# Seven block products for two chunks' keys and values, pre-norm gain folded into the weights, output weights split late

**Profile.** How to read it: one execution, slowest core, us unless ns; L and a number is a source line. 1 busy time by engine, 2 the same in 40 slices (tenths; PEclk the granted TensorE clock), 3 DMA queues, 4 the chain that set the end, 5 groups by cost and what they waited for, 6 DMA issues and landing times.

```text
span 310.2 us, 4451 instructions; the slowest of 8 cores (307.1 to 310.2 us)
## 1 busy us (share of the span) xinstructions
PE 296.6 (96%) x1471; PEld 247.1 (80%) x1471; DVE 141.1 (45%) x337; ACT 124.2 (40%) x282; POOL 12.2 (4%) x25
## 2 busy tenths in 40 slices
PE   7889798999999999999999999999999999999990
PEld 6669686888888888888888888888888888889880
DVE  2666858837116446263554526344051400234452
ACT  4655779753027526426162514515053100430030
POOL 0000000000001000000000000000000000001100
PEclk9999999999999999999999999999999999999998
DMA  6999877785403533451616132130412510031012
GB/s 136 273 320 307 248 221 214 231 261 176 136 3 115 156 135 93 112 167 38 169 42 199 22 113 85 52 135 2 136 26 112 160 43 2 0 93 42 2 53 84
DMA packets 12118, 38.14 MB, mean 123 GB/s; under 512 B 1600, under 2 KB 2752, under 8 KB 12096
## 3 DMA queue, kind: packets, MB, share of 16 engines
q1 hardware_dynamic: 12096, 37.86, 40.1%
HBM read 36.81 MB, written 1.05 MB: 122 GB/s over the span
## 4 chain that ended last, share of the span: by engine, by line
PE 81%; DMA 10%; SPq 2%; ACT 2%; issue 2%; DVE 2%; DVEq 0%; POOLq 0%; ACTq 0%
PE proj L461 62%; PE proj L642 7%; DMA stage<-w_blocks 7%; PE ps_state L535 4%; DMA stage<-x_turned 3%; PE proj L585 2%; SPq L401 2%; PE ps_pair L553 1%; PE ps_pair L557 1%; PE ps_pair L621 1%; PE ps_pair L624 1%; PE ps_turn L599 1%; PE ps_turn L572 1%; PE ps_turn L513 1%; PE ps_pair L610 1%
## 5 line engine op out<-in xcount | busy, mean ns | idle before, releaser
L461 PE MATMUL proj<-w_sb,x_sb 128*128 128x512 f32 (+1 forms) x960 | 221.4, 388 | 2.0 <-DVE w_sb L898 1.9
L461 PEld LDWEIGHTS proj<-w_sb,x_sb 128*128 128x128 f32 x960 | 174.8, 188 | 38.0 <-issue 3.2
L889 DVE SCALAR_TENSOR_TENSOR x_sb<-stage,gain,x_sb 128x128 fp32r<-128x128 f32 x112 | 31.6, 347 | 25.7 <-ACT x_sb L706 25.2
L776 ACT ACTIVATE kv_sb<-proj,rs 128x512 f32<-128x512 f32 x14 | 9.7, 691 | 79.9 <-PE proj L461 79.9
L706 ACT ACTIVATE x_sb<-stage,gain 128x128 fp32r<-128x128 f32 x112 | 34.4, 393 | 0.1
L898 DVE TENSOR_TENSOR w_sb<-stage,w_sb 128x1024 fp32r<-128x1024 f32 x18 | 21.6, 1223 | 11.8 <-ACT w_sb L722 11.7
L722 ACT CAST w_sb<-stage 128x1024 fp32r<-128x1024 f32 x18 | 18.3, 1053 | 4.8 <-DMA stage<-w_blocks 4.8
L977 DVE TENSOR_TENSOR kv_sb<-proj,kwr 128x512 f32<-128x512 f32 x14 | 9.7, 691 | 20.8 <-PE proj L461 20.4
L439 POOL TENSOR_TENSOR rs<-zs,minus_half 128x1 f32<-128x1 f32 x16 | 8.8, 549 | 232.8 <-DVE zs L918 232.8
L795 ACT ACTIVATE score<-score,ntop 128x129 f32<-128x129 f32 x16 | 6.3, 395 | 28.2 <-DVE ntop L999 28.2
L535 PEld LDWEIGHTS ps_state<-kv_sb 128*128 128x128 f32 x112 | 14.6, 191 | 1.1
(11 more groups left out here) (111 smaller groups left out, 205.9 us busy)
## 6 DMA issues: line engine op xcount, KB each, us to landing
stage<-w_blocks SPq DMA_DIRECT2D x19, 512.0 KB, 5.5
stage<-x_rows SPq DMA_DIRECT2D x17, 512.0 KB, 5.5
stage<-x_turned SPq DMA_DIRECT2D x14, 512.0 KB, 4.8
stage<-w_out_att SPq DMA_DIRECT2D x4, 512.0 KB, 6.1
stage<-w_out_ret SPq DMA_DIRECT2D x4, 512.0 KB, 5.5
stage<-x_turned SPq DMA_DIRECT2D x8, 128.0 KB, 6.9
gates<-w_blocks SPq DMA_DIRECT2D x2, 512.0 KB, 13.4
out<-gates SPq DMA_DIRECT2D x4, 256.0 KB, 2.5
```

The source lines that it names most:

```text
L461: mm = nc.tensor.matmul(bank[:, 0:width], x_sb[:, xn, xp, k, :], w_sb[:, home, wp, k, 0:width], start=(first and k == ks[0] and xp + wp == 0),
L776: nc.scalar.activation(v_sb[:, ci % 2, :], proj[1][:, :], ACT.Copy, scale=rs[:, ci + 2:ci + 3]).then_inc(v_kept, 1)
L889: last = nc.vector.scalar_tensor_tensor(out=x_sb[:, x_home(n), 1, k, :], in0=raw[:, P * k:P * (k + 1)], scalar=gain[:, k:k + 1], in1=x_sb[ ...
```

**Timings so far.**

| | us |
|---|---|
| median of three executions | 310.60 (310.24 to 311.36) |
| profiled execution: span of the slowest core | 310.2 |
| spans of the 8 cores | 307.1 to 310.2 |
| TensorE matmul busy | 296.6 (96%) |
| VectorE busy | 141.1 (45%) |
| ScalarE busy | 124.2 (40%) |
| GpSimd busy | 12.2 (4%) |

**Task.**

```python
h = rms_norm(x, g_pre)
rq, rk, rv, rg, aq, ak, av, ag = split(h @ w_in)     # w_in 1024 x 3328
ret = retention(rq, rk, rv) * silu(rg)               # 4 heads of 128, decayed, per-head norm
att = window_attention(aq, ak, av, sinks) * silu(ag) # 8 heads of 64, window 128, ALiBi
out = concat(ret, att) @ w_out                       # 1024 x 1024
x = x + rms_norm(out, g_post)
```

**Modification.**

- Of the 14 early chunks two stay as they were ("plain"). The other twelve are taken as six pairs (a, b). With rows a and b, and x and the weights halved along the inner dimension (A1, A2, B1, B2; K1, K2 of `rk`, V1, V2 of `rv`), a pair's keys and values come from seven products of half the inner dimension (12 matmuls each) in place of eight: P1 = A1 K1, P2 = A2 K2, P3 = (A2 - S2) V2, P4 = B2 T4, P5 = S1 T1, P6 = S2 T2, P7 = (A1 - B1) T3, where S1 = -(B1 + B2), S2 = B1 + B2 - A1, T1 = K1 - V1, T2 = V2 + T1, T3 = V2 - V1, T4 = K2 - T2. P1, P6, P7 and P4 add up in one PSUM bank, and are read out between them.
- The two chunks have different row norms. A's columns are multiplied by the ratio of the norms, which a matmul of ones with a diagonal (`spread_rho`) spreads over the partitions, once a pair. The scales of the keys take up what is left.
- `g_pre` is multiplied into the weights as they are split, not into x.
- The combined weights T1 to T4 are made on VectorE from 4 MB of additional loads, while the last blocks are projected and in the first chunks.
- The output weights are loaded and split in the last pair and after it, into the slots of combined weights that are no longer wanted; the staging buffers are 3 in place of 4.
- The order of the blocks is now rq, rv, rk in place of rq, rk, rv.

```diff
+PRODUCTS = [("P1", 0)]
+for _s in range(PAIRS):
+    PRODUCTS += [("P5", _s), ("P6", _s), ("P2", _s), ("P7", _s)]
+    PRODUCTS += [("P1", _s + 1)] if _s + 1 < PAIRS else []
+    PRODUCTS += [("P4", _s), ("P3", _s)]
...
-            def chunk_half(ci, half):
-
-                if ci == 0:
-                    pe.wait_ge(*evacuated(len(BANKED) - 2 + half))
-                else:
-
-                    pe.wait_ge((k_kept, v_kept)[half], ci)
-                    if half == 0:
-                        pe.wait_ge(split_lo, nth_split(("x", ci + 2)))
-                project(proj[half], half, x_home(ci + 2), range(KT), SEC, True, True).then_inc(unit_done, 1)
...
+            def spread_rho(s):
+                pe.wait_ge(diag_made, s + 1)
+                if s == 0:
+                    pe.wait_ge(v_kept, 1)
+                else:
+                    pe.wait_ge(a2_scaled, s)
+                if s >= 4:
+                    pe.wait_ge(att_gated, s - 3)
+                nc.tensor.matmul(rho_cols(s), ones, diag[:, :], start=True, stop=True).then_inc(rho_spread, 1)
...
+            def bank_ready(p, s):
+                if p == "P1":
+                    pe.wait_ge(*((ka_kept, s) if s else (k_kept, 1)))
+                elif p == "P5":
+                    pe.wait_ge(*((kb_kept, s) if s else (k_kept, 2)))
+                elif p == "P2":
+                    pe.wait_ge(*((va_kept, s) if s else (v_kept, 2)))
+                elif p == "P6":
+                    pe.wait_ge(p1_scaled, s + 1)
+                elif p == "P7":
+                    pe.wait_ge(p16_kept, s + 1)
+                elif p == "P4":
+                    pe.wait_ge(p167_kept, s + 1)
+                else:
+                    pe.wait_ge(vb_kept, s + 1)
...
+            def right_ready(p):
+                if p in ("P5", "P7"):
+                    pe.wait_ge(t_lo, 2 * HALF_KT - 1)
+                elif p == "P6":
+                    pe.wait_ge(t_lo, 2 * HALF_KT)
+                elif p == "P4":
+                    pe.wait_ge(t4_lo, 2)
+
+            def product(g):
+                p, s = PRODUCTS[g]
+                bank = proj[BANKS[s][{"P5": 1, "P3": 1, "P2": 2}.get(p, 0)]]
+                bank_ready(p, s)
+                if s == 0:
+                    right_ready(p)
+                pe.wait_ge(left_lo, g + 1)
+                for k in range(HALF_KT):
+                    for xp, wp in passes:
+                        mm = nc.tensor.matmul(bank[:, :], left(g, xp)[:, k, :], w_sb[:, RIGHT_SLOT[p], wp, k, :],
+                                              start=(p in ("P1", "P5", "P2") and k == 0 and xp + wp == 0),
+                                              stop=(k == HALF_KT - 1 and xp == 1), skip_group_check=True)
+                mm.then_inc(product_done, 1)
...
+            for s in range(PAIRS):
+
+                product(nth_product("P5", s) - 1)
+                if s >= 1:
+                    pair_state(s - 1)
+                else:
+                    spread_rho(1)
+                if s == PAIRS - 1:
+                    ret_score(0)
+
+                product(nth_product("P6", s) - 1)
+                if s in (3, 5):
+                    turn_mix(1, (s - 3) // 2)
+                if s == PAIRS - 1:
+                    ret_score(1)
+
+                product(nth_product("P2", s) - 1)
+                if s == PAIRS - 1:
+                    ret_score(2)
+
+                product(nth_product("P7", s) - 1)
+                if 1 <= s <= 4:
+                    att_turn(s - 1)
+                if s == PAIRS - 1:
+                    ret_score(3)
+
+                if s + 1 < PAIRS:
+                    product(nth_product("P1", s + 1) - 1)
+                product(nth_product("P4", s) - 1)
+                if s + 2 < PAIRS:
+                    spread_rho(s + 2)
+                if 1 <= s <= 4:
+                    att_sum(s - 1)
+
+                product(nth_product("P3", s) - 1)
+                if s <= 3:
+                    att_score(s)
             project_out(0, 0, 1)
-            kv(N_CHUNKS - 1)
+            pair_state(PAIRS - 1)
             project_out(0, 1, 1)
...
+            def load_t(j):
+                if j == 0:
+                    sp.wait_ge(split_lo, nth_split(("w", 1, 1)))
+                else:
+                    sp.wait_ge(t_lo, 2 * j)
+                sp.dma_start(t_pair, w_pairs[j, :, :]).then_inc(t_pair_in, 16)
+                sp.dma_start(t_late, w_late[j, :, :]).then_inc(t_late_in, 16)
+
+            def load_t4(m):
+                if m == 0:
+                    sp.wait_ge(t_lo, 2 * HALF_KT)
+                else:
+                    sp.wait_ge(t4_lo, m)
+                sp.dma_start(t_pair, w_k_late[m, :, :]).then_inc(t_k_in, 16)
...
+            def t_make(j):
+                k1, v1 = t_pair[:, 0:SEC], t_pair[:, SEC:DM]
+                g1, g2 = gain[:, j:j + 1], gain[:, HALF_KT + j:HALF_KT + j + 1]
+                dve.wait_ge(t_pair_in, 16 * (j + 1))
+                nc.vector.tensor_scalar(v1, v1, g1, None, ALU.mult).then_inc(t_gained, 1)
+                dve.wait_ge(t_gained, j + 1)
+                nc.vector.scalar_tensor_tensor(out=k1, in0=k1, scalar=g1, in1=v1, op0=ALU.mult,
+                                               op1=ALU.subtract).then_inc(t1_made, 1)
+                dve.wait_ge(t_late_in, 16 * (j + 1))
+                nc.vector.scalar_tensor_tensor(out=v1, in0=t_late, scalar=g2, in1=v1, op0=ALU.mult,
+                                               op1=ALU.subtract).then_inc(t3_made, 1)
+                dve.wait_ge(t1_made, j + 1)
+                nc.vector.scalar_tensor_tensor(out=t_late, in0=t_late, scalar=g2, in1=k1, op0=ALU.mult,
+                                               op1=ALU.add).then_inc(t2_made, 1)
...
+            def t_low(j):
+                slots = slice(T1_SLOT, T3_SLOT + 1, T3_SLOT - T1_SLOT)
+                dve.wait_ge(t_hi, 2 * j + 1)
+                nc.vector.tensor_tensor(w_sb[:, slots, 1, j, :], t_pair.rearrange("p (e c) -> p e c", e=2),
+                                        w_sb[:, slots, 0, j, :], ALU.subtract).then_inc(t_lo, 1)
+                dve.wait_ge(t_hi, 2 * j + 2)
+                nc.vector.tensor_tensor(w_sb[:, T2_SLOT, 1, j, :], t_late, w_sb[:, T2_SLOT, 0, j, :],
+                                        ALU.subtract).then_inc(t_lo, 1)
...
+            def t4_make(m):
+                dve.wait_ge(t_k_in, 16 * (m + 1))
+                dve.wait_ge(t_lo, 2 * HALF_KT)
+                raw = t_pair.rearrange("p (k c) -> p k c", k=2)
+                for i in range(2):
+                    j = 2 * m + i
+                    last = nc.vector.scalar_tensor_tensor(out=raw[:, i, :], in0=raw[:, i, :],
+                                                          scalar=gain[:, HALF_KT + j:HALF_KT + j + 1],
+                                                          in1=w_sb[:, T2_SLOT, 0, j, :], op0=ALU.mult, op1=ALU.subtract)
+                last.then_inc(t4_begun, 1)
+                dve.wait_ge(t4_begun, m + 1)
+                nc.vector.tensor_tensor(raw, raw, w_sb[:, T2_SLOT, 1, 2 * m:2 * m + 2, :],
+                                        ALU.subtract).then_inc(t4_made, 1)
...
+            def make_s1(s):
+                dve.wait_ge(b1_in, 16 * (s + 1))
+                dve.wait_ge(b2_in, 16 * (s + 1))
+                nc.vector.scalar_tensor_tensor(out=s1, in0=b1, scalar=-1.0, in1=b2, op0=ALU.mult,
+                                               op1=ALU.subtract).then_inc(s1_made, 1)
+
+            def make_s3(s):
+                dve.wait_ge(a1_scaled, s + 1)
+                dve.wait_ge(b1_in, 16 * (s + 1))
+                nc.vector.tensor_tensor(s3, a1, b1, ALU.subtract).then_inc(s3_made, 1)
+
+            def make_s2(s):
+                dve.wait_ge(s1_made, s + 1)
+                dve.wait_ge(a1_scaled, s + 1)
+                nc.vector.scalar_tensor_tensor(out=s2, in0=s1, scalar=-1.0, in1=a1, op0=ALU.mult,
+                                               op1=ALU.subtract).then_inc(s2_made, 1)
+
+            def make_s4(s):
+                dve.wait_ge(a2_scaled, s + 1)
+                dve.wait_ge(s2_made, s + 1)
+                nc.vector.tensor_tensor(s4, a2, s2, ALU.subtract).then_inc(s4_made, 1)
+
+            def left_low(p, s):
+                g = nth_product(p, s) - 1
+                dve.wait_ge(left_hi, g + 1)
+                nc.vector.tensor_tensor(left(g, 1), by_head(left_raw[p]), left(g, 0), ALU.subtract).then_inc(left_lo, 1)
...
+            def keep_ka(s):
+                dve.wait_ge(product_done, nth_product("P2", s))
+                dve.wait_ge(p1_scaled, s + 1)
+                dve.wait_ge(kv_summed, PLAIN + s)
+                for h in range(RET_HEADS):
+                    cols = slice(P * h, P * (h + 1))
+                    last = nc.vector.scalar_tensor_tensor(out=k_sb[:, 0, cols], in0=proj[BANKS[s][2]][:, cols],
```

(121 more changed lines are left out.)

794 lines of the change are left out of this document (534 added, 260 removed).

**Estimate beforehand.** TensorE was taken to bound the kernel: 310.6 - 16.5 (matmuls removed) + 0.8 (norm-ratio matmuls) + 3 (waits in pairs) + 3 (combined weights) = 300.9 us. Predicted 300.5 us, range 295.5 to 306.5.

**After the run.** New time over old: 1.0695, so slower.

The changed kernel takes 333.12 us (median of four, 331.34 to 333.38) where the kernel before takes 310.90 us (310.24 to 311.36): ratio 1.0695, 95% interval 1.0669 to 1.0722. It is 22.2 us slower, where 10 us less had been forecast. The profiled execution has a span of 331.6 us on its slowest core (324.4 to 331.6 over the eight), against 310.2.

A forecast was written before the change was run, and what follows sets the result against it.

The forecast's parts named there:

- half a microsecond of waits in each pair: In the six pairs: vector engines 60 to 75% busy in fixed order, estimated to cost 3 us of waits in all.
- 3 us of waiting for the combined weights: First pair: P5, P6 or P4 waits 3 us, as making the weights takes some 54 us, P4 coming after about 51.
- TensorE bounds the kernel: Where the change acts, TensorE is always busy; 72 matmuls fewer at 0.229 us each save 16.5 us.
- Vector engines in a pair, 60 to 75% busy: Per pair: about sixteen VectorE operations, some 11 us plus attention, fit beside some 23 us of TensorE work.
- The clock: TensorE was read at full granted clock from 70 to 110 and 130 to 170 us; no clock loss was priced.
- Gain in the weights neutral: Folding the gain into weights: two operations of 512 for one of 1024, fewer on x; no net cost.
- Late output weights 0 to 1 us: Near the end: output weights are loaded just ahead of their use, costing 0 to 1 us.
- The way to the other side: In-order chains pace each pair, not TensorE; at 4 us more than its matmuls per pair, about 319 us.
- being slower at all: Whole kernel: chance 0.08 of slower, against 0.88 for faster by over 0.5% and 0.04 for within 0.5%.

**Why the prediction was wrong.**

The main cause first. The seven-product scheme does save what it should: with the same number of matmuls (72) cut out of the kernel before, 313.8 us fell to 297.1, 16 to 17 us less. Two things beside it, on the other engines, cost more than that. The runs were made on different chips, so they are compared by their ratio to the kernel before, at which the changed kernel stands at 1.0695.

- Putting the attention's exponentials behind a split on ScalarE costs about 11 us: moving these alone ahead of it brought the ratio to 1.033 to 1.035 (324.04 us against 313.80).
- Making the combined weights T1 to T4, in six rounds of load, sums and splits through one buffer, costs about 16 us: with the exponentials moved and no combined weights made, the ratio fell from there to 0.983 (305.36 against 310.74). In that run the products take halves of `rv` in their place, so the early keys and values are not those wanted, but TensorE has the same matmuls. On the same chip the kernel with all combined weights, the exponentials moved and the hand-over from the plain chunks to the pairs in a better order took 319.97 us, 14.6 more. What is priced is the making as a whole; single buffer and amount of work were not told apart.

In us of a 310.9 us kernel, -16.5 + 16 + 11 make 10.5 of the 22.2 us measured. Some 11 us are left; the traces show where most of them lie, but no run isolates them (below). So two terms of the forecast's sum failed: half a microsecond of waits in each pair, and 3 us of waiting for the combined weights.

Point by point:

- TensorE bounds the kernel, so a matmul less is 0.229 us saved, 16.5 us in all: right, by the run that cut 72 matmuls.
- Vector engines in a pair, 60 to 75% busy: about right. In the second pair VectorE is busy 15.88 of 30.87 us, with the exponentials moved 15.83 of 25.80 (61%).
- From that, "half a microsecond of waits a pair, 3 us in all": this step failed: one misplaced group of exponentials alone cost about 11 us, the slower clock behind its waits included. The waits do not come from how busy an engine is but from what stands ahead of what in its queue. The maxima for the exponentials were ready at 167.56 us; ScalarE stood idle from 165.3 to 170.0 in front of the high part of S1 (the sum -(B1 + B2), which VectorE had not made yet), and TensorE waited 2.99, 2.99, 2.63 and 2.28 us in four pairs, 10.9 us. I had counted the waits of products and had not followed the attention, which is woven between them.
- The clock: not in the sum at all, and this failed too. TensorE's granted clock was 1.00 in the stretches read before. On the slowest core of the changed kernel it was 0.50 for over 5 us behind each of the two gaps of 2.99 us, and 24 matmuls took 8.2 us in place of 5.7, 4.9 us for the two. There a gap cost 5.5 us and not 3. In all the pairs TensorE was busy for 153.0 us with what takes 144.7 at full clock, some 8 us lost beside 15.4 us of waits. The other cores paid less: behind the sixteen gaps of 2.98 to 2.99 us of all eight, the 24 matmuls took 6.7 to 8.2 us thirteen times and 5.7 three times, and the two longest are on the core that was slowest. The Trainium skill, in "TensorE: Matmul & The Clock Gate", section "HAM oscillation — how this bites in real kernels", warns that pauses between bursts of matmuls bring the half clock back; the trace agrees for the two gaps of the slowest core (0.50 behind them), and shows none behind its gaps of 2.63 and 2.28 us (1.00).
- Combined weights, rounds of "about 9 us each", 54 us from the first rk block, of which 3 us would be waited for: this term was mis-sized, and it is the largest: leaving the making out saved about 16 us. From the start of the rk block (78.5 us) to the end of the last round (141.7) it was 63 us, the rounds that end in it 9.4 to 20.4 us each. And the wait was not only that of a product for its weights: the load queue stood for 17 us ahead of such a load, ScalarE 9.43 us for rows behind it, VectorE 5.28 us, and TensorE 10.00 us for a small copy that does not need the weights at all.
- Gain in the weights neutral: not contradicted by the trace, though no run isolates it. The last own block ends at 89.7 us after (78.45 plus two blocks of 24 matmuls and their overlap) and 91.4 before (85.64 plus 5.74).
- Late output weights 0 to 1 us: not contradicted. The stretch from the first output product to the end took 37.6 us against 35.5, 0.9 of it the state of one more chunk. TensorE waits 1.05 us for the state and 1.22 us for a gate there, not for an output weight.
- The way to the other side named in the prediction was that the in-order chains of a pair (sum, high part, low part, read-outs) pace it, 4 us a pair, 319 us. The size came out: the pairs took 168.4 us for the 144.7 that their matmuls need, 4 us a pair more. The mechanism did not: 10.9 of the 15.4 us of waits are for the exponentials, and with these moved the second pair took 25.80 us with TensorE busy for 25.57, so the chain of sums, splits and read-outs does not pace a pair. What it had right is that in-order queues, and not busy engines, make the waits; being slower at all was given a chance of 0.08 against rows that showed engines half idle, and such rows cannot exclude it.

What stays open. With both causes out of the way (exponentials moved, no combined weights) the trace shows pairs of 150.5 us, 5.8 more than the 144.7, 3.4 of it in six short waits, and an end of 39.4 us for 35.5, with one wait of 1.94 us and 12 matmuls of 4.6 us in place of 3.0 behind it. These, about 10 us, are read from one trace and not tested. Nor is it shown that a second buffer for the rounds would bring the 16 us back: reordering around the rounds, in three versions, made between 1.7 us more and 2 us less.

**What to carry to other kernels.**

When matmuls are traded for sums and splits on other engines, do not price the trade by the busy share: write down each in-order queue around the change and ask of every instruction what it waits for and who stands behind it; an idle engine in front of a late operand blocks ready work just as a busy one does. Of a multi-round preparation (load, sum, split) through one buffer, count the rounds from issue to issue (9.4 to 20.4 us here, about 9 forecast), and ask what stands behind each of their waits. A second buffer, or waits with nothing urgent behind them, is what one would try next; neither was tested here. And on a TensorE that never paused before, a gap of 3 us can cost nearly twice its length, as it did on the slowest core, where the clock halved behind it.

**What was not expected of the hardware.**

In the changed kernel the granted clock of the slowest core fell to 0.50 behind gaps of 2.99 us and stayed at 1.00 behind gaps of 2.63 and 2.28 us, though TensorE had been busy for over 10 us ahead of each. The length of the gap alone does not decide it. On all eight cores of that run the 24 matmuls behind the gaps of 2.27 to 2.63 us took 5.7 us. In the version with only the hand-over reordered, which has the same gaps, they took 6.9 to 7.4 us behind five of sixteen, as here on core 7:

```profile
228.18 0.63 PE L791 MATMUL ps_turn<-cst,score 128*128 128x128 f32 x4 [2.60 <-ACT score L1105]
228.56 7.34 PE L758 MATMUL proj<-w_sb,x_sb 128*128 128x512 f32 x24
```

And behind the gap of 1.94 us near the end of the version without combined weights, 12 matmuls took 4.59 us in place of 3.0. With the exponentials moved, a gap of 2.86 us in the first pair was followed within 10 us by one of 1.84, and the 12 matmuls behind that one took 4.55.

A scalar_tensor_tensor of 512 elements takes 0.747 us on VectorE where its scalar is the gain, a value for each partition, and 0.684 where it is the constant -1; a tensor_tensor of the same size takes 0.68 to 0.69.
